# Four-layer transformer kernel: nine weight cells for the Strassen up-projection, its fourth weight sum on GpSimd, and another SBUF layout

**Trace summary.** How to read it: one execution, slowest core, us unless ns; L and a number is a source line. 1 busy time by engine, 2 the same in 40 slices (tenths; PEclk the granted TensorE clock), 3 DMA queues, 4 the chain that set the end, 5 groups by cost and what they waited for, 6 DMA issues and landing times. The chain is left out here.

```text
span 2405.3 us, 32546 instructions
## 1 busy us (share of the span) xinstructions
PE 2356.6 (98%) x12840; PEld 1931.1 (80%) x12840; DVE 1291.3 (54%) x2210; ACT 1044.4 (43%) x1654; POOL 1209.9 (50%) x915
## 2 busy tenths in 40 slices
PE   8999999999999999999999999999999999999997
PEld 6777688989877767888987769788889779788887
DVE  4687586565447866766555455322225768322224
ACT  5445564444343456543445455322224485322223
POOL 4435277777343253877773453554454334454442
PEclk9999999999999999999999999999999999999999
DMA  5213123333222221232332212322332312332331
GB/s 164 80 62 106 36 92 102 111 100 98 79 88 88 61 89 53 91 120 88 113 116 77 77 36 71 105 90 85 106 105 88 105 53 89 105 96 80 105 105 53
DMA packets 153975, 214.58 MB, mean 89 GB/s; under 512 B 7776, under 2 KB 94944, under 8 KB 153568
## 3 DMA queue, kind: packets, MB, share of 16 engines
q1 hardware_dynamic: 153824, 212.51, 27.2%
HBM read 208.30 MB, written 2.10 MB: 87 GB/s over the span
## 5 line engine op out<-in xcount | busy, mean ns | idle before, releaser
L410 POOL TENSOR_TENSOR w_lo<-raw,w_hi 128x512 fp32r<-128x512 f32 (+2 forms) x600 | 769.6, 1317 | 1007.2 <-ACT w_hi L349 999.5
L448 PE MATMUL ps<-h_hi,w_hi 128*128 128x512 f32 (+1 forms) x1248 | 509.2, 408 | 10.9 <-POOL w_lo L410 10.6
L448 PE MATMUL ps<-h_hi,w_lo 128*128 128x512 f32 (+1 forms) x1248 | 489.5, 392 | 0.0
L448 PE MATMUL ps<-h_lo,w_hi 128*128 128x512 f32 (+1 forms) x1248 | 489.0, 392 | 0.0
L349 ACT ACTIVATE w_hi<-raw 128x2048 fp32r<-128x2048 f32 (+2 forms) x145 | 247.5, 1726 | 236.1 <-PE ps L448 98.8
L448 PE MATMUL ps<-hid_hi,w_hi 128*128 128x512 f32 x736 | 292.6, 397 | 4.7 <-DVE hid_lo L1114 2.7
L448 PEld LDWEIGHTS ps<-h_hi,w_hi 128*128 128x128 f32 (+1 forms) x1248 | 234.7, 188 | 74.5 <-issue 17.9
L448 PE MATMUL ps<-hid_hi,w_lo 128*128 128x512 f32 x736 | 287.9, 391 | 0.0
L448 PE MATMUL ps<-hid_lo,w_hi 128*128 128x512 f32 x736 | 287.5, 391 | 0.0
L448 PEld LDWEIGHTS ps<-h_lo,w_hi 128*128 128x128 f32 (+1 forms) x1248 | 234.4, 188 | 53.0 <-issue 5.7
L448 PEld LDWEIGHTS ps<-h_hi,w_lo 128*128 128x128 f32 (+1 forms) x1248 | 233.9, 187 | 53.2 <-issue 0.4
(11 more groups left out here) (380 smaller groups left out, 4960.2 us busy)
## 6 DMA issues: line engine op xcount, KB each, us to landing
raw<-in_w_down SPq DMA_DIRECT2D x32, 1024.0 KB, 5.0
raw_u<-in_w_up SPq DMA_DIRECT2D x28, 1024.0 KB, 5.4
raw<-in_ffn_w_gate SPq DMA_DIRECT2D x44, 512.0 KB, 3.9
raw<-in_ffn_w_up SPq DMA_DIRECT2D x44, 512.0 KB, 4.9
raw<-in_w_in SPq DMA_DIRECT2D x20, 1024.0 KB, 5.1
raw<-in_ffn_w_down SPq DMA_DIRECT2D x20, 1024.0 KB, 5.0
raw<-in_w_out SPq DMA_DIRECT2D x8, 1024.0 KB, 5.3
raw<-in_ev_w_in SPq DMA_DIRECT2D x8, 1024.0 KB, 5.3
```

The source lines that it names most:

```text
L410: pool.tensor_tensor(slot.lo(k)[:, 0:slot.width], raw[r][:, k, 0:slot.width], slot.hi(k)[:, 0:slot.width].bitcast(F32), ALU.subtract).then ...
L448: mm = pe.matmul(o, lh, rh, start=first and q == 0, stop=last and q == 2, skip_group_check=True)
```

**Timings so far.**

| | before |
|---|---|
| median of 3 runs | 2407.44 us (2405.17 to 2408.21) |
| the profiled execution's own time | 2407.12 us |
| its span | 2405.3 us |
| TensorE (PE) busy | 2356.6 us, 98% |
| VectorE (DVE) busy | 1291.3 us, 54% |
| ScalarE (ACT) busy | 1044.4 us, 43% |
| GpSimd (POOL) busy | 1209.9 us, 50% |
| HBM read | 208.30 MB |

**Reference program.**

```python
def hybrid_layer(x, attn_norm_w, w_in, ret_norm_w, kv_norm_w, w_uk, w_uv, w_out, mlp_norm_w, w_up, w_down, pos):
    h = rms_norm(x, attn_norm_w)
    proj = h @ w_in
    ...
    x = x + mixed @ w_out
    h = rms_norm(x, mlp_norm_w)
    return x + jnp.square(jax.nn.relu(h @ w_up)) @ w_down      # w_up 1024x4096, w_down 4096x1024
...
def second_block(x, ...):
    for layer in range(DEPTH):
        h = rmsnorm(x, mix_pre_g[layer])
        ...                                                    # forgetting attention and pool, or RG-LRU
        x = x + rmsnorm(m, mix_post_g[layer])
        h = rmsnorm(x, ffn_pre_g[layer])
        x = x + rmsnorm(swiglu(h, ffn_w_gate[layer], ffn_w_up[layer], ffn_w_down[layer]), ffn_post_g[layer])
    return x
```

**Modification.**

1. The SBUF layout is new: the arrays start at 1,152 bytes in place of 16,512, x and the raw buffers go behind a region of 69,248 bytes that holds the cells, and the other arrays move with them. 2. The Strassen slots go round nine cells of their own, and the down slots take w_hi/w_lo 0 and 1 in turn. 3. The fourth sum of each slot (w12 minus the second sum) is made by GpSimd in place of VectorE, ahead of the low part of unit 2. 4. ScalarE and VectorE do their work in a slightly other order: B's second and third sum come behind the four additions of the down group, the first copy of P1 (L1678) comes ahead of units 3 to 6, one unit fewer of the next B slot is made early, and in the first Strassen group the second `middle` comes between the evacuations of group 0.

```diff
@@ -110,7 +111,7 @@
 def build(nc, a, out):
     ctx = ExitStack()
     with ctx:
-        top = [16512]
+        top, end = [1152], [229368]
         t_off = {}
 
         def place(name, shape, dt=F32, where=None):
@@ -127,21 +128,23 @@
         def two(t):
             return t[:].rearrange("p (b t) -> p b t", b=2)
 
-        x = place("x", [P, DB, S])
         h_hi, h_lo = place("h_hi", [P, DB, S], F32R), place("h_lo", [P, DB, S], F32R)
         hid_hi, hid_lo = place("hid_hi", [P, DB, S], F32R), place("hid_lo", [P, DB, S], F32R)
-        raw = [place(f"raw{i}", [P, KT, 512]) for i in range(RING)]
         w_hi = [place(f"w_hi{i}", [P, KT, 512], F32R) for i in range(RING)]
         w_lo = [place(f"w_lo{i}", [P, KT, 512], F32R) for i in range(RING)]
         tab = place("tab", [P, T_SHARED])
+        sq_both = place("sq_both", [P, 2, S])
+        tmp_both = place("tmp_both", [P, 2, S])
+        region, region_end = top[0], top[0] + REGION
+        top[0] = region_end
+        x = place("x", [P, DB, S])
+        raw = [place(f"raw{i}", [P, KT, 512]) for i in range(RING)]
         vec = place("vec", [P, V_ALL])
         bf = place("bf", [FOX_H, 1])
         both_g = place("both_g", [P, DB])
         wf_hi, wf_lo = place("wf_hi", [P, DB, FOX_H], F32R), place("wf_lo", [P, DB, FOX_H], F32R)
-        sq_both = place("sq_both", [P, 2, S])
         sq = [sq_both[:, i, :] for i in range(2)]
         rstd, rs2 = place("rstd", [P, S]), place("rs2", [P, S])
-        tmp_both = place("tmp_both", [P, 2, S])
         tmp = [tmp_both[:, i, :] for i in range(2)]
         for i in range(2):
             t_off[f"sq{i}"], t_off[f"tmp{i}"] = t_off["sq_both"] + 4 * S * i, t_off["tmp_both"] + 4 * S * i
@@ -154,11 +157,12 @@
         colT = place("colT", [P, TB * IDX_H + 2 * TB])
         singles = place("singles", [P, 3])
         eps_c, one, spare = (singles[:, i:i + 1] for i in range(3))
-        region = top[0]
-
-
-
-        for i, off in ((2, region + 16384), (3, region + 32768), (4, region), (5, t_off["h_hi"])):
+        end[0] = region_end
+        acc_at = region + 32768 + 4192
+
+
+
+        for i, off in ((2, region), (3, region + 16384), (4, acc_at), (5, t_off["h_hi"])):
             w_hi.append(place(f"w_hi{i}", [P, KT, 512], F32R, where=off))
             w_lo.append(place(f"w_lo{i}", [P, KT, 512], F32R, where=off + 8192))
         raw_u = [place(f"raw_u{i}", [P, 8, 256], where=t_off[f"raw{i}"]) for i in range(RING)]
@@ -177,13 +181,13 @@
             cell_lo[name, i] = place(f"c_lo_{name}{i}", [P, 512], F32R, where=off_lo)[:]
             cell_f[name, i] = place(f"c_f_{name}{i}", [P, 512], where=off_lo)[:]
 
-        for i in range(5):
-            more_cell("more", i, region + 32768 + 4096 * i, region + 32768 + 4096 * i + 2048)
-        more_cell("more", 5, t_off["pT_more"], t_off["stat"])
+        for i in range(8):
+            more_cell("more", i, region_end - 4096 * (i + 1), region_end - 4096 * i - 2048)
+        more_cell("more", 8, t_off["pT_more"], t_off["stat"])
         for i in range(8):
             more_cell("t", i, region + 2048 * i, region + 16384 + 2048 * i)
-        assert region + 32768 + 5 * 4096 <= 229368
-        turn_of_cells = [(b, k) for b in range(2) for k in range(KT)] + [("more", i) for i in range(6)]
+        assert region + 32768 <= region_end - 8 * 4096 and acc_at + 16384 <= region_end
+        u_cells = [("more", i) for i in range(9)]
         u_q = [two(t) for t in (tmp[0][:], tmp[1][:], sq[0][:], sq[1][:])]
         u0_q = [tmp[1], sq[0], sq[1]]
         u_p1, u_p16 = two(p_more), two(rs2)
@@ -299,7 +303,9 @@
                     if i == 1:
                         slot.unit_end.append(("bank_ready", HALF * (g + 1)))
                     self.units += ends
-                    self.sums += len(SUMS)
+                    self.sums += len(SUMS) - 1
+                    self.fourths += 1
+                    slot.fourth = self.fourths
                     self.slots.append(slot)
                 before = next((p.g for p in reversed(self.groups) if p.half == half), None)
                 self.groups.append(Group(g, first, [UNITS, UNITS], half, before))
@@ -366,7 +372,10 @@
                 if slot.free[i] is not None:
                     act.wait_ge(sems[slot.free[i][0]], slot.free[i][1])
                 if i in SUMS:
-                    act.wait_ge(sems["sum_done"], slot.sum0 + SUMS.index(i) + 1)
+                    if i == SUMS[3]:
+                        act.wait_ge(sems["fourth_done"], slot.fourth)
+                    else:
+                        act.wait_ge(sems["sum_done"], slot.sum0 + SUMS.index(i) + 1)
                     of = unit(cell_f[slot.cells[i]])
                 else:
                     of = quarter(s, *SINGLE[i])
@@ -384,8 +393,8 @@
                 i = SUMS[n]
                 if slot.free[i] is not None:
                     dve.wait_ge(sems[slot.free[i][0]], slot.free[i][1])
-                if n in (1, 3):
-                    dve.wait_ge(sems["sum_done"], slot.sum0 + (n + 1) // 2)
+                if n == 1:
+                    dve.wait_ge(sems["sum_done"], slot.sum0 + 1)
                 o, p, q, op = ((s1, w21, w22, ALU.add), (s2, s1, w11, ALU.subtract), (s3, w11, w21, ALU.subtract),
                                (s4, w12, s2, ALU.subtract))[n]
                 sg["sum_done"].by(dve.tensor_tensor(o, p, q, op))
@@ -396,9 +405,18 @@
                 for k in range(slot.rows):
                     if slot.quarters:
                         pool.wait_ge(sems["hi_split"], slot.split - slot.rows + k + 1)
+                        if k == SUMS[1]:
+                            if slot.free[SUMS[3]] is not None:
+                                pool.wait_ge(sems[slot.free[SUMS[3]][0]], slot.free[SUMS[3]][1])
+                            pool.wait_ge(sems["sum_done"], slot.sum0 + 2)
+                            pool.tensor_tensor(unit(cell_f[slot.cells[SUMS[3]]]), quarter(s, 0, 1),
+                                               unit(cell_f[slot.cells[k]]), ALU.subtract).then_inc(sems["fourth_done"], 1)
                         if k in SUMS:
 
-                            pool.wait_ge(sems["sum_done"], slot.sum0 + (2, 4, 3, 4)[SUMS.index(k)])
+                            if k in (SUMS[0], SUMS[2]):
+                                pool.wait_ge(sems["sum_done"], slot.sum0 + (2, 0, 3)[SUMS.index(k)])
+                            else:
+                                pool.wait_ge(sems["fourth_done"], slot.fourth)
                             of = unit(cell_f[slot.cells[k]])
                         else:
                             of = quarter(s, *SINGLE[k])
@@ -1302,11 +1320,15 @@
                 first = turns[(end - pl.s_ffn - 2) % 4]
                 assert first < 2
             for pl, nxt in zip(plans[:DEPTH], plans[1:]):
-                turn = 0
+                turn = downs = 0
                 for i in range(pl.s_mlp, nxt.s0):
                     slot = st.slots[i]
-                    slot.cells = [turn_of_cells[(turn + k) % len(turn_of_cells)] for k in range(slot.rows)]
-                    turn += slot.rows
+                    if slot.quarters:
+                        slot.cells = [u_cells[(turn + k) % len(u_cells)] for k in range(slot.rows)]
+                        turn += slot.rows
+                    else:
+                        slot.cells = [(downs % 2, k) for k in range(slot.rows)]
+                        downs += 1
                     if i >= pl.s_mlp + 2:
                         slot.buf = None
                 for n in range(2):
@@ -1715,8 +1737,9 @@
                 for j in range(1, CH1):
                     ua = u_slot(j)
                     if j >= 2:
+                        units_hi(act, ua + 1, 2, 3)
+                        p1_copy(j, 0)
                         units_hi(act, ua + 1, 3, 7)
-                        p1_copy(j, 0)
                     rows_hi(act, ua + 2, 0, 4)
                     rows_hi(act, ua + 3, 0, 3)
                     if j >= 2:
@@ -1726,7 +1749,7 @@
                         squared(j, n)
                     if j < CH1 - 1:
                         units_hi(act, ua + 4, 0, 7)
-                        units_hi(act, ua + 5, 0, 3)
+                        units_hi(act, ua + 5, 0, 2)
                     else:
                         stream_hi(act, nxt.s0 + 2)
                 for k in range(DB):
@@ -1945,6 +1968,8 @@
                     b = st.slots[u_slot(j) + 1]
                     dve.wait_ge(*at("p7_added", 2 * j))
                     sg["relu_ready"].by(relu(u_q[0], u_q[0], 1))
+                    if j == 1:
+                        dve.wait_ge(*at("hid_lo_done", HALF))
                     dve.wait_ge(sems["unit_used"], b.unit0 + 5)
                     sg["bank_free"].by(relu(two(bank(j, 0)), u_q[1], 0))
                     dve.wait_ge(sems["unit_used"], b.unit0 + 6)
@@ -1968,12 +1993,12 @@
                 units_sum(dve, ua, 0, 2)
                 t_total(2)
                 t_total(3)
```

(26 more changed lines are left out.)

**After the run.** Run time went up by 3.0%.

| | before | changed |
|---|---|---|
| median of 4 runs | 2407.82 us | 2479.93 us (2477.14 to 2480.98) |
| span of the profiled execution | 2405.3 us | 2479.2 us |
| mean granted clock of TensorE | 0.996 | 0.984 |

The ratio is 1.0298, 95% interval 1.0280 to 1.0315: 72 us slower.

What follows compares the result with a forecast made beforehand. TensorE was taken to bound the changed stage, the MLP of the first two layers. 2407 us plus 57 for stalls plus 16 for the clock gave 2480 us, range 2450 to 2500 us.

Steps and rivals of the forecast that it cites:

- the chain: First two layers' MLP: B's late low parts delay the down load, then P1's copy, 5.4 us against 0.64 us margin.
- The step: Slot B: fourth sum waits for A's unit 3 cell, free about 422.7 us; lo halves end near 430.3, before 424.9 us.
- The stalls: TensorE waits 4.8 us per up group, in groups 2 to 7 of two layers, 12 times: 57 us.
- The clock: TensorE's granted clock falls behind each new stall, some 1.7 us lost each, up to 20 us; 16 us taken.
- The new memory order: SBUF layout of the arrays: the prediction has no term for it.
- The sum: Whole kernel: 2407 + 57 for stalls + 16 for the clock = 2480 us.
- The first group: First up group: counted as zero, its old TensorE wait of 2.2 us gone and a new one like it.

**Why the prediction was right, and where its terms were off.**

The forecast was 2480 us, slower, and 2479.93 us were measured. The direction and the chain behind it were foreseen; that the total fits to within 1 us is luck, as two misses cancel.

**The chain was as forecast, and it is the cause.** The main cause of the 72 us: each Strassen group has two slots, A and B, of seven units, and ScalarE copies P1, the first product of each slot, out of its PSUM bank before TensorE may go on with that slot's fifth unit. The copy for slot B stands in ScalarE's program behind three rows of the next down slot, that slot's load now lands 6.0 us later against the group's start, and TensorE waits for the copy. With that copy alone moved ahead of the rows, everything else as changed, the kernel took 2394.32 us against 2479.93: the 85.6 us that the chain costs are gone, and with them all twelve waits (59.0 us). TensorE's wait was put down to GpSimd in the profile, as a low part ended at the same moment; that one reordering of ScalarE removes it shows that it was the copy.

**Why the load is late.** The step said that the fourth weight sum of slot B may be made only when unit 3 of slot A has given up its cell (the buffer of one split unit), 5.8 us after the group's start, and that GpSimd's low parts of B queue behind it. In the trace the sum starts 6.4 us after the group's start and B's low parts end at 14.0 us (forecast: 13.4; before: 8.0). With 14 cells in place of nine the low parts ended at 10.9 us, the stall shrank from 5.2 to 1.9 us in the same group and the kernel took 2431.31 us. So the cells make 3.1 of the 6.1 us of delay and 48.6 us of the time. The other 2.9 us, still there with 14 cells, are GpSimd's: from the same moment on it has one sum and one low part more to make. The two are not simply added: with nine cells and the sum back on VectorE the kernel took 2472.62 us, 7.3 us less, as the low parts then still ended at 13.5 us. The new order of VectorE's and ScalarE's work that came with the change was not undone in any run, so its share is not shown. All of this counts only because a late load lies ahead of the copy.

**The stalls: right.** Forecast 12 times 4.8 us, 57 us. Measured 12 waits, 59.0 us in all.

**The clock: mechanism right, term too small.** Forecast 16 us, from a dip behind a stall of 2.2 us in the kernel before. Measured: behind a stall of about 5 us the granted clock stays at the lower level (0.50) for 3 to 7 us, and the Strassen matmuls lose 11.2 us in their intervals in one layer and 11.0 us in the other. The 12 shorter stalls with 14 cells, 2.1 us on average, cost 1.3 us in both layers together.

**The new memory order: a term that was missed.** The sum gave it no time. Alone it makes the kernel 10.5 us faster (2397.10 against 2407.64 us); of the 8.6 us between the two traces 8.0 us lie in the two SwiGLU stages. The weight buffers 2 and 3 of the SwiGLU stages stood at remainder 96 modulo 256 bytes, the activations at 128; now both stand at 128, and a matmul of 512 columns on them starts every 226.7 ns in place of 233.3 ns. Moving the region with those buffers by 32 bytes, all else in the new order, brought the longer interval back (2405.73 us), by 64 bytes too (2404.39 us, with the MLP's cells made fast at the same time). Moving it 32 KB higher, with the remainder kept, did not (2398.62 us).

**The first group: right within 1 us.** It was counted as zero. Its old wait went from 2.2 to 1.5 us, but TensorE now waits three times in the down slots behind it, which take 24.4 us in place of 22.3 us; with the matmuls in between, up group 1 and its down slots take 46.4 us in the first layer where they took 46.3 us.

**The sum.** 2407.8 less 10.5 for the memory order, less 2.8 for the rest of the change without its stalls (2397.10 to 2394.32 us), plus 85.6 for the chain is 2480.1 us; as each term is a difference of two measured times, the sum has to close. In the term of 2.8 us the down slots of the MLP, now in buffers 0 and 1 and all at 227 ns, take 3.0 us less behind groups 2 to 6, and the rest nearly cancels. The forecast had 57 and 16 for the chain, 12.6 us short, and missed 13.3 us of gain.

The Trainium skill, page "Perfetto Trace Analysis", section "Identifying Performance Opportunities", reads the same gap repeating on the engine that should be saturated as a sign that there may not be enough SBUF or PSUM for the next tile, that is, too few buffers. The runs agree in half: more cells shortened the gap from 5.2 to 1.9 us, but with nine cells and one copy moved it was gone.

**What to carry to other kernels.**

When a change delays one engine's side work, follow what stands behind the delayed result in the program of every engine that waits for it, down to short operations that the bottleneck engine needs: here a copy of 0.36 us with 0.64 us to spare cost 86 us. A small operation that frees the bottleneck belongs ahead of any wait for a load in its engine's program. And measure a new memory order alone, by the distance of the matmuls' starts, as it can move the time without any instruction changing.

**What was not expected of the hardware.**

- The place of the weights in SBUF sets how fast matmuls with fp32r operands follow each other. With weights and moving operand at remainder 128 modulo 256 bytes a matmul of 128x512 starts every 226.7 ns; with weights at remainder 96, 160 or 192 every 233.3 to 233.5 ns, and at remainder 0 every 232.4 ns, at a granted clock of 1.00 and with every row 0.39 or 0.40 us long. All runs had the activations at 128, so whether equal remainders are wanted or 128 itself is open, and the mechanism too. The Trainium skill, page "TensorE: Matmul & The Clock Gate", section "Back-to-back issue gap", gives N/2.4 + 2.5 ns for an isolated warm matmul, by estimate 215.8 ns for 512 columns, and about 131 ns for a sustained stream with a weight load for each; both intervals measured here, in such a stream, are longer than either, and the measurement decides for this kernel.
- The page "SBUF — State Buffer" of the Trainium skill, section "Who interferes with whom", states that among the engines only the port pair that VectorE and GpSimd share causes contention. The runs do not contradict it: with the region 32 bytes higher the matmuls started every 233.5 ns also in 12 us (from 1652 us) in which VectorE and ScalarE did nothing and GpSimd was busy for 3.6 us.
- How much of the clock a stall costs is not proportional to its length: 0.1 us a group behind 12 stalls of 2.1 us on average, 1.9 us a group behind 12 stalls of 4.9 us. Nor does length alone decide: in the kernel before with the memory order alone, the same stall of 2.1 us, once in each layer, left the granted clock at 1.00 in the first layer and brought it to 0.71 and 0.72 over two stretches of 3 us in the second.
